# Unread matrix products on TensorE in the drains of two feed-forwards, an output projection and a join

## The chip, the cores and the metric

The kernel runs on one core of a Trainium2 chip. The metric is the device time of one execution in microseconds (us), lower is better. Where a stretch of the trace is named, its times count from the start of the profiled span.

## The reference, cut to what matters

One token sequence (16 meta tokens and 1024 tokens of 1024 features) goes through two blocks. The first has two layers, a pooling mixer and a windowed attention, each followed by a SwiGLU feed-forward; the second has a gated branch, a recurrent branch and an output projection.

```
hs = hs + rms_norm(mix, norm_mix_post[layer])
h = rms_norm(hs, norm_ffn_pre[layer])
hs = hs + rms_norm(swiglu(h, w_gate_up[layer], w_down[layer]), norm_ffn_post[layer])
...
o = jnp.concatenate([out_a, out_b], axis=-1) @ w_out
x = _layer_norm(ALPHA * x + gate * o, ln_g, ln_b, LN_EPS)
```

Every large product is computed as three TensorE products of rounded halves (high by high, high by low, low by high), so each stage needs its input both as a high part, XH, and as a low part, XL, with features on the partitions. The weights are split the same way, on ScalarE (high) and VectorE (low), as they land.

## The kernel before, in words

The program is a row of stages. Each stage is a block in which every engine runs its own list of instructions in order; a stage begins when all five engines have left the one before. Four places are touched.

**The two feed-forwards** (`strassen_ffn`, names f0 and f1). After the down projection's steps, the last four steps are computed tile by tile (128 tokens at a time), so that the four last token tiles (LATE: 5 to 8 in f0, whose tile 0 is the meta tokens, and 4 to 7 in f1) finish one after the other. Each goes through a `Tail`: ScalarE squares and sums (L582), VectorE scales by the norm (L590, L592, L593) and adds the residual (L596); TensorE turns the tile into feature-major form (`Tail.tensor`; L706 in f0, a product with a diagonal matrix, 16 instructions a tile; L708 in f1, 8 transposes a tile); ScalarE makes XH of it (in f1 first a modulation of 8 pieces, L624, then L627; in f0 L627) and VectorE makes XL (L670). This goes on when TensorE has no products left, and is called the drain here. TensorE's list ends with the main products (L1618 to L1620) and then `for t in LATE: tail.tensor(pe, t)` (L1681, L1682), where each turn waits until its tile is there (semaphore xn in f0, x in f1). The last tile is turned in two halves. ScalarE's and VectorE's lists for the drain are written out by hand in a loop over k (0 to 5): ScalarE squares tile k, then makes the high part of an earlier tile. ScalarE also issues the store of each tile to the residual in DRAM.

**The attention's output projection** (`project_tokens`, name w_o, Tail p2). TensorE makes tile t of the second half of the columns and turns tile t - 3 (LAG) in between. After the last product it turns tiles 5, 6 and 7 (L2038, L2039; L708, 8 transposes a tile), each as soon as VectorE has made its normed rows p2xn (L689). The next stage is f1, which starts with products (L1513 to L1515) on weights that are fetched ahead.

**The join of the recurrent output** (`join_stage`). For eight tiles TensorE turns four 128 x 128 pieces (L3418) into one of two buffers, ScalarE makes XH (L3428) and VectorE XL (L3439); every second tile they also make XH and XL of one gate row (L3426, L3436). TensorE waits before tile t for the low part of tile t - 2. The last stage, the output projection w_out, follows: TensorE works over the input features k in order, four token tiles at once, and waits for each pair of weight rows to be fetched and split (L1944, L1977).

`project_tokens` also makes w_in_a, the stage behind f1, whose first weights (k = 0) are fetched ahead and whose next (k = 1) VectorE splits at L1974; in both, four token tiles are worked on at once for each k, 12 products. The stage behind f0 is w_q, products L1869 to L1871.

Of the kernel before, what the change touches and what calls it, by code (L numbers as in the profile page):

```python
# [10 lines left out]
P = 128  # L11
# [4 lines left out]
NT = SEQ // P  # L16
# [699 lines left out]
def strassen_ffn(b, fetch, name, layer, off, NS, make_tail, first_gain):  # L716
# [16 lines left out]
    with b.stage() as ctx:  # L733
        ps = b.ps(ctx, name + "ps", [P, 8, 512])
# [14 lines left out]
        ring = b.sb(ctx, name + "ring", [P, R, 4, 512], f32r)  # L749
# [12 lines left out]
        def cache(j):  # L762
# [6 lines left out]
        s = {n: b.sem(ctx, name + n) for n in ("r0", "chi", "clo", "cls", "sv", "sh", "sl", "t", "hi", "lo", "prod", "cp", "c", "g1", "g2", "h", "chain",  # L769
                                               "hs", "mt", "first", "zs", "ad", "sum_a", "sum_b", "h2", "l2", "pd", "ev", "acc", "last", "meta", "strips", "msum", "mout")}  # L770
# [7 lines left out]
        bank_a, bank_b = ((4, 5, 6, 7), (0, 1, 2, 3)) if off else ((0, 1, 2, 3), (4, 5, 6, 7))  # L778
# [134 lines left out]
        with nc.Block() as block:  # L913
# [597 lines left out]
            def _(pe):  # L1511
# [163 lines left out]
                for t in range(4):  # L1675
                    for n in range(LAST, len(steps)):
                        if t == 0:
                            pe.wait_ge(s["l2"], split_at[n + 1])
                        mm = tile(n, t, bank_a[t], False, n == len(steps) - 1)
                    mm.then_inc(s["pd"], 1)  # L1680
                for t in LATE:  # L1681
                    tail.tensor(pe, t)  # L1682

class Guest:
# [189 lines left out]
                    guest.tensor(pe, M)  # L1875

def project_tokens(b, fetch, name, weights, parts, small, evac, on_act=False, slots=2, raws=3, make_tail=None, order=None, side=None, ready_split=False):

# [1 line left out]
    order = order or list(range(parts))  # L1883
    LAG = 3
    BEGIN = 1 if ready_split else 0
    with b.stage() as ctx:
        raw = b.sb(ctx, name + "raw", [P, raws, 2, 512])
        wH = b.sb(ctx, name + "wH", [P, slots, KC, 512], f32r)
        wL = b.sb(ctx, name + "wL", [P, slots, KC, 512], f32r)
        pr = b.ps(ctx, name + "pr", [P, 4, 512])  # L1890
# [6 lines left out]
        with b.nc.Block() as block:  # L1897
# [104 lines left out]
            @block.tensor  # L2002
            def _(pe):
                def product(c, t, k):
                    u = c * NT + t
                    if u >= 4 and k == 0:
                        pe.wait_ge(s["out"], u - 3)
                    o = pr[:, u % 4]
                    xh, xl = (x[:, k, P * t:P * (t + 1)] for x in (b.XH, b.XL))
                    wh, wl = wH[:, c % slots, k], wL[:, c % slots, k]  # L2010
                    if c == 0 and k < BEGIN:
                        wh, wl = b.first_high[:, :], b.first_low[:, :]
                    pe.matmul(o, xh, wh, start=(k == 0), stop=False)  # L2013
                    pe.matmul(o, xh, wl, start=False, stop=False)  # L2014
                    last = pe.matmul(o, xl, wh, start=False, stop=(k == KC - 1))  # L2015
                    if k == KC - 1:
                        last.then_inc(s["unit"], 1)
                    elif k % 2 and t == NT - 1 and c + slots < parts:
                        last.then_inc(s["left"], 1)

                for c in range(parts):
                    for k in range(KC):
                        if c == 0 and k == 0:
                            if not ready_split:
                                pe.wait_ge(s["lo"], 1)
                        elif k % 2 == 0 or c == 0 and k == 1:
                            pe.wait_ge(s["lo"], c * NP + k // 2 + 2 - BEGIN)
                        for t in range(4 if c == 0 else 1):
                            product(c, t, k)
                    for t in range(4 if c == 0 else 1, NT):  # L2030
                        for k in range(KC):
                            product(c, t, k)
                        if tail and c == parts - 1 and t >= LAG:
                            tail.tensor(pe, t - LAG)
                        if side and c == parts - 1:
                            side.tensor(pe, t)
                if tail:
                    for t in range(NT - LAG, NT):  # L2038
                        tail.tensor(pe, t)  # L2039

class BiasTable:
# [318 lines left out]
def layer1_mixer(b, residual_out, x1, ada_rows, bias_table):  # L2361

    ins = b.ins
    with b.stage() as ctx:
        KT = b.sb(ctx, "KT", [P, KVH, P * (NT + 1)])
        V = b.sb(ctx, "V", [P, NT + 1, P])

        QT = b.sb(ctx, "QT", [P, KC, SEQ])
        bias_rows = b.sb(ctx, "bias_rows", [P, HEADS, 2 * P])
        sinks = b.sb(ctx, "sinks_rows", [P, HEADS])  # L2370
        with b.stage() as c2:
            VT = b.sb(c2, "VT", [P, P * (NT + 1)])
            bq = b.sb(c2, "bq", [P, KC])
            bq8 = b.sb(c2, "bq8", [P, KC])
            bk = b.sb(c2, "bk", [P, 1])
            bv = b.sb(c2, "bv", [P, 1])
            gq = b.sb(c2, "gains_q", [P, KC])
            gkv = b.gains_kv
            s_bq = b.sem(c2, "q_bias")
            all_tokens = SLICES_SEQ + [(SEQ, META)]  # L2380
            chunks = [(ins["w_k"].rearrange("(k p) f -> p k f", p=P), all_tokens, gkv[:, :]),
                      (ins["w_v"].rearrange("(k p) f -> p k f", p=P), all_tokens, gkv[:, :])]
            chunks += [(ins["w_q"][0][m], SLICES_SEQ, gq[:, :]) for m in range(KC)]
            kvg = KeyValueGuest(b, c2, KT, VT, V)
            bias = BiasGuest(b, c2, bias_table.table, bias_rows, sinks)
            bias.end = len(chunks)
            ada = AdaGuest(b, c2, ada_rows, len(chunks) - 1)

            def evac(act, m, n, c0, w, bank, _, u):

                cols = slice(P + c0, P + c0 + w) if c0 < SEQ else slice(PAD, P)
                if m == 0:
                    act.activation(KT[0:HD, 0, cols], bank[0:HD], ACT.Identity, bias=bk[0:HD]).then_inc(kvg.kv, 1)
                    act.activation(KT[HD:P, 1, cols], bank[HD:P], ACT.Identity, bias=bk[HD:P]).then_inc(kvg.kv, 1)
                    act.wait_ge(kvg.kv, 2 * n + 2)
                    return None
                if m == 1:
                    act.activation(VT[:, cols], bank, ACT.Identity, bias=bv[:, :]).then_inc(kvg.kv, 1)
                    act.wait_ge(kvg.kv, kvg.keys + n + 1)
                    return None  # L2400
                if m == 2 and n == 0:
                    act.activation(bq8[:, :], bq[:, :], ACT.Copy, scale=HD ** -0.5).then_inc(s_bq, 1)
                    act.wait_ge(s_bq, 1)

                return act.activation(QT[:, m - 2, c0:c0 + w], bank, ACT.Identity, bias=bq8[:, m - 2:m - 1], scale=HD ** -0.5)
            small = [(gq[:, :], ins["gains_q"]),
                     (bq[:, :], ins["b_q"]), (bk[:, :], ins["b_k"]), (bv[:, :], ins["b_v"])]
            project_features(b, lambda sp: b.fetch_first(sp, ins["w_o"][0][0:P, 0:512]), "w_q_", chunks, small, evac, guests=(kvg, bias, ada), ready_split=True)
        attention_stage(b, KT, V, QT, bias_rows, sinks)
    with b.stage() as ctx:  # L2410
        bo = b.sb(ctx, "bo", [P, D])
        project_tokens(b, lambda sp: fetch_gate(b, sp, 1), "w_o_", ins["w_o"][0], 2, [(bo[:, :], rows_of(ins["b_o"][0]))],
                       lambda dve, c, t, bank: dve.tensor_tensor(b.Y[:, t, 512 * c:512 * (c + 1)], bank, bo[:, 512 * c:512 * (c + 1)], ALU.add),
                       raws=2, make_tail=lambda c2, ready: Tail(
                           b, c2, "p2", TILES_SEQ, lambda t: residual_out[META + P * t:META + P * (t + 1), :], x1,
                           ins["norm_mix_post"][1], ins["norm_ffn_pre"][1], ready=ready, sole=True, junk=b.Y[:, NT]))

# [986 lines left out]
def join_stage(b, PB, a):  # L3404
# [2 lines left out]
    gate = PB[:, 12:16]  # L3407
    with b.stage() as ctx:
        tp = b.ps(ctx, "join_tp", [P, 2, 4, P])
        s_tp, s_h, s_l, s_gh, s_gl = (b.sem(ctx, "join_" + n) for n in ("tp", "h", "l", "gh", "gl"))  # L3410
        with nc.Block() as block:
            @block.tensor
            def _(pe):
                for t in range(NT):
                    if t >= 2:
                        pe.wait_ge(s_l, t - 1)
                    for c in range(4):
                        mm = pe.transpose(tp[:, t % 2, c], a[:, t, P * c:P * (c + 1)], b.ident[:, :])  # L3418
                    mm.then_inc(s_tp, 1)

            @block.scalar
            def _(act):
# [181 lines left out]
```

## Time and profile before

| what | value |
|---|---|
| median of 3 runs | 2633.77 us |
| lowest and highest of them | 2633.71 and 2639.34 us |
| the profiled execution's own time | 2630.95 us |
| its span, first to last instruction | 2628.9 us |
| TensorE busy, share of the span | 94% |
| mean granted TensorE clock | 0.971 |

The profile shows one execution. A row of its timeline gives the start, the duration, the engine, the line, the operation, what it writes and reads, its size and how many of its kind run in a row; in brackets stands how long the engine sat idle before it, and whose work ended that.
### The profile page before, as it was taken

Reading aid. Unit: us, or ns where it says so; the run is one execution under the profiler, and the core shown is the slowest. Engines: PE = TensorE matmul, PEld = TensorE weight load, DVE = VectorE, ACT = ScalarE, POOL = GpSimd, SP = SyncE. Lnnn points to the kernel's source line nnn. Section 1 sums busy time; section 2 is a strip of 40 time slices with the busy share of each in tenths; the row PEclk is TensorE's granted clock in tenths of the full one; section 3 lists DMA queues with packets and bytes.
Section 4 is the critical chain, followed back from the end, with each engine's and each line's share of the span. In section 5 each row is a group of like instructions: output and inputs, shape, how many; then the busy total and the mean of one; then the engine's idle time right before and its main releaser. Section 6 shows DMA issues by size and latency. Waiting matters only on the chain. (4 is left out here: it accounts for less than half of the span.)

```text
span 2628.9 us, 49816 instructions
## 1 busy us (share of the span) xinstructions
PE 2459.6 (94%) x20273; PEld 2055.6 (78%) x20273; DVE 1495.8 (57%) x2156; ACT 1017.3 (39%) x1779; POOL 189.0 (7%) x192
## 2 busy tenths in 40 slices
PE   9899999999999999989999999997999997777778
PEld 8889999988887766768888888885777776777556
DVE  6855555546874456387655654685244643544366
ACT  6433323344563189153333333457223412333331
POOL 2000000000000045000000000000000000222100
PEclk9899999999999999989999999998999997999879
DMA  6423333357745400332222326862212122000132
GB/s 190 113 82 136 123 113 129 103 193 243 255 142 180 155 3 2 120 132 77 102 102 100 108 92 216 274 228 99 84 29 96 41 72 70 4 4 5 59 116 96
DMA packets 135602, 294.85 MB, mean 112 GB/s; under 512 B 20501, under 2 KB 28982, under 8 KB 133886
## 3 DMA queue, kind: packets, MB, share of 16 engines
q1 hardware_dynamic: 131648, 278.61, 32.0%
q10 hardware_dynamic: 3776, 13.70, 1.4%
q8 instruction: 132, 2.16, 0.3%
q14 instruction: 46, 0.38, 0.0%
HBM read 220.74 MB, written 70.92 MB: 111 GB/s over the span
## 5 line engine op out<-in xcount | busy, mean ns | idle before, releaser
L1618 PE MATMUL f1ps<-f1ring 128*128 128x512 f32 x308 | 120.5, 391 | 2.6 <-DVE f1ring L1428 1.8
L1618 PE MATMUL f0ps<-f0ring 128*128 128x512 f32 x308 | 121.1, 393 | 0.0
L1619 PE MATMUL f0ps<-f0ring 128*128 128x512 f32 x308 | 120.6, 391 | 0.0
L1620 PE MATMUL f0ps<-f0ring 128*128 128x512 f32 x308 | 120.5, 391 | 0.0
L1620 PE MATMUL f1ps<-f1ring 128*128 128x512 f32 x308 | 119.9, 389 | 0.0
L1619 PE MATMUL f1ps<-f1ring 128*128 128x512 f32 x308 | 119.9, 389 | 0.0
L1513 PE MATMUL f0ps<-b1XH,f0highE 128*128 128x260 f32 x384 | 111.3, 290 | 4.1 <-DVE f0lowE L1272 4.1
L1869 PE MATMUL w_in_b_pr<-b1XH,w_in_b_wH 128*128 128x512 f32 x272 | 110.5, 406 | 3.4 <-DVE w_in_b_wL L1818 3.4
L1515 PE MATMUL f0ps<-b1XH,f0lowE 128*128 128x260 f32 x384 | 109.7, 286 | 0.0
L1514 PE MATMUL f0ps<-b1XL,f0highE 128*128 128x260 f32 x384 | 109.7, 286 | 0.0
L1513 PE MATMUL f0ps<-b1XH,Y_rounded 128*128 128x260 f32 x384 | 108.9, 284 | 0.0
L1515 PE MATMUL f0ps<-b1XH,Y_rounded 128*128 128x260 f32 x384 | 108.4, 282 | 0.0
L1514 PE MATMUL f0ps<-b1XL,Y_rounded 128*128 128x260 f32 x384 | 108.3, 282 | 0.0
L1870 PE MATMUL w_in_b_pr<-b1XL,w_in_b_wH 128*128 128x512 f32 x272 | 108.0, 397 | 0.0
L1871 PE MATMUL w_in_b_pr<-b1XH,w_in_b_wL 128*128 128x512 f32 x272 | 108.0, 397 | 0.0
L3043 DVE TENSOR_TENSOR XX<-XX,inv_ps 128x512 f32<-128x512 f32 (+1 forms) x80 | 50.6, 632 | 90.7 <-PE inv_ps L3190 90.4
L1329 DVE TENSOR_TENSOR Y_rounded<-Y,Y_rounded 128x1024 fp32r<-128x1024 f32 x80 | 87.1, 1088 | 21.1 <-ACT Y_rounded L1094 18.8
L1513 PEld LDWEIGHTS f0ps<-b1XH,f0highE 128*128 128x128 f32 x384 | 73.6, 192 | 13.0 <-issue 7.7
L1513 PE MATMUL f1ps<-b1XH,f1highE 128*128 128x512 f32 x192 | 76.7, 399 | 3.2 <-DVE f1lowE L1272 3.2
L2328 POOL TENSOR_TENSOR probs<-probs,attn_rden 128x512 f32<-128x512 f32 x64 | 66.4, 1039 | 175.3 <-DVE attn_rden L2314 175.2
L2306 DVE CUSTOM_DVE_ANT_0 logits<-qk,bias_rows,attn_less_sinks 128x256 f32<-128x256 f32 x128 | 56.8, 482 | 39.0 <-PE qk L2259 38.9
L1094 ACT ACTIVATE Y_rounded<-Y 128x1024 fp32r<-128x1024 f32 x80 | 73.7, 947 | 12.0 <-DVE Y L1317 12.0
(557 smaller groups left out, 7460.7 us busy)
## 6 DMA issues: line engine op xcount, KB each, us to landing
f0hidden<-f0tm SPq DMA_DIRECT2D x74, 256.0 KB, 4.9
f1hidden<-f1tm SPq DMA_DIRECT2D x74, 256.0 KB, 3.0
f0ring_plain<-f0hidden SPq DMA_DIRECT2D x55, 256.0 KB, 3.2
f1ring_plain<-f1hidden SPq DMA_DIRECT2D x55, 256.0 KB, 3.2
b1XH_plain<-in_w_down SPq DMA_DIRECT2D x48, 256.0 KB, 4.6
Y<-in_w_ada SPq DMA_DIRECT2D x8, 1536.0 KB, 6.8
Y<-in_w_gate_up SPq DMA_DIRECT2D x44, 256.0 KB, 2.9
Y<-in_w_gate_up SPq DMA_DIRECT2D x22, 512.0 KB, 3.3
```

Of the source, the lines that this page charges most:

```text
L1094: act.activation(high[par][:, PIECES_HI[n]], raw[par][:, PIECES_LO[n]], ACT.Copy).then_inc(s["hi"], 1)
L1329: dve.tensor_tensor(low[par][:, PIECES_LO[n]], raw[par][:, PIECES_LO[n]], high[par][:, PIECES_HI[n]].bitcast(f32), ALU.subtract).then_inc( ...
L1513: pe.matmul(o, wh, xh, start=first, stop=False, skip_group_check=True)
L1514: pe.matmul(o, wh, xl, start=False, stop=False, skip_group_check=True)
L1515: return pe.matmul(o, wl, xh, start=False, stop=last, skip_group_check=True)
L1618: pe.matmul(o, ah, bh, start=fresh, stop=False, skip_group_check=True)
L1619: pe.matmul(o, ah, bl, start=False, stop=False, skip_group_check=True)
L1620: return pe.matmul(o, al, bh, start=False, stop=last, skip_group_check=True)
L1869: pe.matmul(o, wh, xh, start=(k == 0), stop=False)
L1870: pe.matmul(o, wh, xl, start=False, stop=False)
L1871: last = pe.matmul(o, wl, xh, start=False, stop=(k == KC - 1))
L2328: pool.tensor_tensor(pr[:, i, :, 0:2 * P], pr[:, i, :, 0:2 * P], share, ALU.mult).then_inc(s["pn"], 1)
```

## The change

TensorE runs further products whose results nobody reads. In both feed-forwards, after the main products, TensorE first waits for the semaphore last (VectorE has read tile 0 of the four banks, which the unread products then overwrite), and runs 8 products of 128 x 512 before each of the four turns and 8 more after the last, 40 in all. In the output projection of the attention (warm=10), TensorE waits until VectorE has emptied bank 0 and runs 10 products after each of the last three turns, 30 in all. In the join, TensorE waits before tile 3 for the low part of the first gate row (so that the gate's high part is there), and runs 2 products after the turn of each of the tiles 3 to 6 and 6 after tile 7, 14 in all; they write a PSUM tile of their own. The other users of `project_tokens` keep warm=0.

```diff
@@ strassen_ffn, tensor @@
                     mm.then_inc(s["pd"], 1)
+                pe.wait_ge(s["last"], 1)
                 for t in LATE:
+                    for i in range(8):
+                        pe.matmul(ps[:, bank_a[0]], ring[:, 0, 2, 0:P], ring[:, 0, 3], start=True, stop=True, skip_group_check=True)
                     tail.tensor(pe, t)
+                for i in range(8):
+                    pe.matmul(ps[:, bank_a[0]], ring[:, 0, 2, 0:P], ring[:, 0, 3], start=True, stop=True, skip_group_check=True)
@@ project_tokens, tensor @@
                 if tail:
+                    if warm:
+                        pe.wait_ge(s["out"], parts * NT - 3)
                     for t in range(NT - LAG, NT):
                         tail.tensor(pe, t)
+                        for i in range(warm):
+                            pe.matmul(pr[:, 0], b.XH[:, 0, 0:P], wH[:, (parts - 1) % slots, 0], start=True, stop=True)
@@ layer1_mixer @@
-                       raws=2, make_tail=lambda c2, ready: Tail(
+                       raws=2, warm=10, make_tail=lambda c2, ready: Tail(
@@ join_stage @@
         tp = b.ps(ctx, "join_tp", [P, 2, 4, P])
+        idle = b.ps(ctx, "join_idle", [P, 512])
...
                     if t >= 2:
                         pe.wait_ge(s_l, t - 1)
+                    if t == 3:
+                        pe.wait_ge(s_gl, 1)
                     for c in range(4):
                         mm = pe.transpose(tp[:, t % 2, c], a[:, t, P * c:P * (c + 1)], b.ident[:, :])
                     mm.then_inc(s_tp, 1)
+                    if t >= 3:
+                        for i in range(2 if t + 1 < NT else 6):
+                            pe.matmul(idle[:, :], b.XH[:, 0, 0:P], b.XH[:, 4, 0:512], start=True, stop=True)
```

## Rows read from the trace of the kernel before

**Rows 1.** The page: busy time by engine, and the granted clock in 40 slices.

```profile
PE 2459.6 (94%) x20273; PEld 2055.6 (78%) x20273; DVE 1495.8 (57%) x2156; ACT 1017.3 (39%) x1779; POOL 189.0 (7%) x192
...
PEclk9899999999999999989999999998999997999879
```

**Rows 2.** Windows: us, then busy time (instructions) by engine, granted clock, DMA share, GB/s.

```profile
1170.40:1179.70 9.30, 9.30 (x42) 7.52 (x41) 8.04 (x5) 3.27 (x4) 0.00 (x0) 1.00 0.21 81
1839.94:1845.90 5.96, 5.96 (x14) 4.70 (x15) 0.80 (x2) 1.69 (x2) 0.05 (x1) 0.50 0.80 231
1166.50:1170.10 3.60, 3.57 (x8) 2.81 (x9) 1.16 (x3) 0.83 (x2) 0.00 (x0) 0.50 0.89 278
2524.50:2528.50 4.00, 3.94 (x9) 3.14 (x10) 0.70 (x2) 0.63 (x1) 0.00 (x0) 0.50 0.78 247
```

**Rows 3.** Timeline of the drain of f0 and the start of w_q.

```profile
787.37 1.95 PE L706 MATMUL f0ps<-p1xn,Y 128*128 128x128 f32 x16
...
789.35 1.02 ACT L627 ACTIVATE b1XH<-f0ps 128x1024 fp32r<-128x1024 f32 x1 [1.49 <-PE f0ps L706]
...
794.93 5.32 PE L706 MATMUL f0ps<-p1xn,Y 128*128 128x128 f32 x32 [2.94 <-DVE p1xn L684]
...
796.22 0.29 DVE L684 TENSOR_SCALAR p1xn<-identity,p1st 128x128 f32<-128x128 f32 x1
...
799.55 2.42 DVE L670 TENSOR_TENSOR b1XL<-f0ps,b1XH 128x1024 fp32r<-128x1024 f32 x3 [3.04 <-ACT b1XH L627]
...
803.04 0.48 PE L1869 MATMUL w_q_pr<-b1XH,first_high 128*128 128x512 f32 x1 [2.80 <-PEq L194]
```

**Rows 4.** Timeline of the drain of w_o.

```profile
1156.26 1.97 PE L708 MATMUL p2tp<-identity,p2xn 128*128 128x128 f32 x8 [5.39 <-DVE p2xn L689]
...
1158.79 1.60 PE L708 MATMUL p2tp<-identity,p2xn 128*128 128x128 f32 x8 [0.56 <-DVE p2xn L689]
...
1162.23 1.10 PE L708 MATMUL p2tp<-identity,p2xn 128*128 128x128 f32 x8 [1.84 <-DVE p2xn L689]
...
1163.55 1.29 DVE L670 TENSOR_TENSOR b1XL<-p2tp,b1XH 128x512 fp32r<-128x512 f32 x2 [0.25 <-ACT b1XH L627]
```

**Rows 5.** Windows of one us each: as in rows 2.

```profile
1153.00:1154.00 1.00, 0.00 (x0) 0.00 (x0) 0.90 (x2) 1.00 (x2) 0.00 (x0) 0.52 0.00 0
1159.00:1160.00 1.00, 1.00 (x6) 1.00 (x6) 0.68 (x1) 1.00 (x2) 0.00 (x0) 0.57 0.00 0
1163.00:1164.00 1.00, 0.33 (x3) 0.09 (x1) 0.75 (x2) 1.00 (x2) 0.00 (x0) 0.64 0.00 0
```

**Rows 6.** Timeline of the drain of f1 and the start of w_in_a.

```profile
1817.20 1.91 PE L708 MATMUL f1ps<-identity,Y 128*128 128x128 f32 x16
1818.33 2.90 ACT L624 ACTIVATE p3xn<-f1ps,p3shift,p3scale 128x128 f32<-128x128 f32 x8 [5.37 <-PE f1ps L708]
...
1826.48 1.97 PE L708 MATMUL f1ps<-identity,Y 128*128 128x128 f32 x8 [7.37 <-DVE Y L596]
...
1828.54 2.90 ACT L624 ACTIVATE p3xn<-f1ps,p3shift,p3scale 128x128 f32<-128x128 f32 x8 [0.55 <-PE f1ps L708]
...
1836.72 0.69 DVE L670 TENSOR_TENSOR b1XL<-p3xn,b1XH 128x512 fp32r<-128x512 f32 x1 [1.36 <-ACT b1XH L627]
...
1839.94 0.76 PE L2013 MATMUL w_in_a_pr<-first_high,b1XH 128*128 128x512 f32 x1 [6.71 <-PEq L194]
...
1843.40 0.69 DVE L1974 TENSOR_TENSOR w_in_a_wL<-w_in_a_raw,w_in_a_wH 128x512 fp32r<-128x512 f32 x1 [5.99 <-ACT w_in_a_wH L1936]
```

**Rows 7.** Timeline of the join and the start of w_out.

```profile
2516.51 1.97 PE L3418 MATMUL join_tp<-identity,Y 128*128 128x128 f32 x8 [0.56 <-DVE b3XL L3439]
...
2518.52 0.60 ACT L3428 ACTIVATE b3XH<-join_tp 128x512 fp32r<-128x512 f32 x1 [0.26 <-PE join_tp L3418]
...
2521.24 1.28 DVE L3439 TENSOR_TENSOR b3XL<-join_tp,b3XH 128x512 fp32r<-128x512 f32 x2
...
2532.74 0.50 PE L2013 MATMUL w_out_pr<-w_out_wH,b3XH 128*128 128x512 f32 x1 [0.49 <-DVE w_out_wL L1977]
```

More of the change, by code:

```diff
@@ L1875, in _, with project_tokens @@
                     guest.tensor(pe, M)
-def project_tokens(b, fetch, name, weights, parts, small, evac, on_act=False, slots=2, raws=3, make_tail=None, order=None, side=None, ready_split=False):
+def project_tokens(b, fetch, name, weights, parts, small, evac, on_act=False, slots=2, raws=3, make_tail=None, order=None, side=None, ready_split=False, warm=0):
     order = order or list(range(parts))
```

## The prediction

> **What bounds the kernel now.** I read the page first: TensorE is busy for 94% of the span, and its granted clock is 1.00 nearly everywhere [rows 1]. So time is lost where TensorE has nothing to do and where its clock is down. The change works on four such places, so I then read a timeline and the clock in short windows at each. The reader should see three things. First, what a low clock costs: at clock 1.00 some 40 products of 512 columns start in 9.30 us, one each 0.232 us, and at 0.50 it is 14 in 5.96 us, one each 0.426 us [rows 2]. Second, how often a stage starts at 0.50: three of the four stages behind the changed places do, w_in_a with 14 slow products, f1 with 8 and w_out with 9 [rows 2]; w_q after f0 starts fast (its first product lasts 0.48 us, that of w_in_a 0.76) [rows 3, 6]. Third, that a drain is a chain through three engines in which ScalarE waits for TensorE's turns: 1.49 us in f0 [rows 3], 5.37 and 0.55 us in f1 [rows 6], 0.26 us in the join [rows 7]. Whatever stands in TensorE's list ahead of such a turn can lengthen that chain.
>
> The most that faster starts could return is the slow products' excess: 5.96 - 14 x 0.232 = 2.7 us for w_in_a, 3.60 - 8 x 0.232 = 1.7 us for f1, 4.00 - 9 x 0.232 = 1.9 us for w_out.
>
> **The change part by part.** All 124 products are additions; nothing is removed. Their nearest rows are the products of the same shape and kind: 0.232 us each at the full clock, 0.426 at half [rows 2]. The added waits are free: tile 0 of the last four was read by VectorE, bank 0 of w_o emptied, and the gate row split before TensorE comes there; TensorE's own turns are what is queued behind them.
>
> *f0.* TensorE turns tile 5 from 787.37 to 789.3, and ScalarE is waiting for it (1.49 us) [rows 3]. Eight products in front are 8 x 0.232 = 1.9 us, all exposed: tile 5 is turned by 791.2, and ScalarE and VectorE, which work on in the order of their lists, hand over tiles 7 and 8 some 1.9 us later: the diagonal of tile 8, made at 796.22, comes at about 798.1. Now TensorE: tile 6 follows after 8 more products (until 794.9), 8 more end at 796.8, tile 7 takes 1.9 (16 turns at full clock, row one) until 798.7, 8 more until 800.6, and tile 8 until 802.5, where it was 800.2. Before, tiles 7 and 8 took 5.32 us for what takes 3.9 at the full clock [rows 3]; the products hold the clock up, so 1.4 us return, and they are in this sum already. VectorE's last piece ends 1.9 to 2.3 us later. The last 8 products end at 804.4, against VectorE's old end at 799.55 + 2.42 = 801.97: no engine enters the next stage before TensorE is done, so **+2.4 us**. w_q started at full clock already, so it returns nothing. Bounds: 0 (if the turns gained cover all), 3.8 (16 products exposed).
>
> *w_o.* The products stand behind the turns here, so the idle 5.39 us ahead of tile 5 stays, and tile 5 is turned at half clock, 1156.26 to 1158.23 [rows 4]. The clock had gone down at 1153 and came up at about 1159.9 [rows 5]. The ten products behind it start at 1158.23: 1.6 us of them slow (4 products), the other 6 in 1.4 us, so tile 6 is turned from 1161.3, not 1158.79, until 1162.3. Ten more end at 1164.6, and tile 7, ready at 1162.23 as before, starts 2.4 us late. VectorE's end goes from 1163.55 + 1.29 = 1164.84 to 1167.2; TensorE turns tile 7 until 1165.7 and its last ten end at 1168.0, which is 3.2 us behind the old end. In return f1 starts at full clock, as TensorE has been idle for only some 1.7 us: -1.7 us. Together **+1.5 us**. Bounds: -1.7 (all products hidden), +10.2 (all at half clock and nothing returned, worked out under rival D).
>
> The clock's behaviour needs care here. Between 1156.26 and 1159.9 TensorE ran transposes alone, and the clock rose [rows 5]; the products only add to that. The Trainium skill says otherwise (TensorE: Matmul & The Clock Gate, Part 4, PE-mode transpose): the full clock does not engage for transposes, as they don't count as the engine's work in the same way. By this rule the products in w_o alone raise the clock, as long after 1158.23 as it took after 1156.26, so four or five more of them run slow and w_o gets about 0.9 us worse, 7.2 us in all instead of 6.3. The trace disagrees with it, and I go by the trace; a later rise is the mild form of rival D.
>
> *f1.* Turns of tiles 4 and 5 start at 1817.20, and ScalarE has waited 5.37 us when it starts on tile 4 at 1818.33; from there to the end its list is nearly full, with one wait of 0.55 us [rows 6]. Eight products in front of tile 4 are again 1.9 us of pure delay. Those in front of tile 5 (turned by 1822.9, while ScalarE is with tile 4 until 1820.2 + 2.9 = 1823.1 in the first of its steps alone) and of tile 6 are hidden. Tile 6 is ready at 1828.3; TensorE has then been idle since 1824.8, 3.5 us. In w_o the clock fell some 2.1 us after the last turn [rows 4, 5] (the 5.39 us there end at 1156.26), so I take it as down again: tile 6 is turned in 1.97 us as before, the eight behind it end about when tile 7 is there. The last eight end near 1837 to 1838, before VectorE's end (1836.72 + 0.69 + 1.9 = 1839.3). The stage ends as before by the store of the last tile, 2.5 us behind VectorE. TensorE is idle for over 3 us before w_in_a, so I expect its start at half clock again and nothing returned: **+1.9 us**. Even with a fast start, the second weights are split only at 1843.40 + 0.69 = 1844.1, 4.1 us in, when twelve fast products have taken 2.8: of 2.7 us at most some 1.2 come back. Bounds: -1.2 - 0.6 = -1.8 (that return, the wait of 0.55 gone, the eight hidden) and +3.9 (tile 7 also held up by eight slow ones, less what was idle).
>
> *Join.* Two products after each turn from tile 3. At half clock they are 0.85 us; before tile 4 TensorE had 0.56 us to spare [rows 7], so +0.3 there, and the pair before tile 5 comes on ScalarE's path, which waited 0.26 us at 2518.52. If the clock comes up by then, the pair costs 0.46 less what the four faster turns behind it give back; I take **+0.5 us**, between 0 and +1.3. The last six end before VectorE's 2521.24 + 1.28 = 2522.5 or close to it. w_out may then start fast, but returns nothing: its TensorE waits at 2532.74 for weights split at L1977 [rows 7], a fetch counted from the stage's start, and 1.9 us saved before that only lengthen the wait.
>
> **Sum.** 2.4 + 1.5 + 1.9 + 0.5 = 6.3 us. The profiled execution took 2630.95 us (span 2628.9 and 2.05 around it), 2.8 us under the median of 2633.77; the same steps on the median give 2640.1.
>
> **The rivals.**
> *A, the forecast:* products in front of turns lengthen three drains by more than one faster start returns, +6.3 us, 2640.1.
> *B, the products pay:* they fit where TensorE is idle and every start is fast. For it speak the idle times of 5.39 and 7.37 us [rows 4, 6]; against it that neither is where the first eight or ten products stand. It gives -1.7 (f1) - 1.2 (w_in_a) - 0.6 (f1's drain) - 1.0 (f0's turns) = -4.5, 2629.3.
> *C, nothing shows:* what the drains lose, the starts (w_in_a by chance fast as well) return, within 2 us: 2633.8.
> *D, the slower side:* in w_o the clock stays at half through all thirty products. Its place is the stretch from 1158.23; each ten then cost 4.3 us, tile 7 ends at about 1170.8 and TensorE at 1175.0, 10.2 us behind the old end, and f1 starts slow or a bit faster. With the rest 2.4 + 10.2 + 1.9 + 1.3 = 15.8, 2649.6. It decides if the clock, which came up 3.6 us after the first turn, does not come up within the first ten; half of it (one group of ten slow) gives about 2644. For it speaks that the clock fell again at 1163 right behind a turn [rows 5].
>
> **Chances.** A 0.55, B 0.14, C 0.16, D 0.15. A measurement of this kernel can tell about 0.3% from no change, 7.9 us. Beyond 2641.7 lie most of D and the upper part of A (its terms are each good to about 1.5 us): 0.22. Below 2625.9 lies nearly nothing, as even B ends at 2629.3: 0.03. The rest is 0.75. The range goes from 2631.5 (into C, half of B left out) to 2646 (half of D).
>
> **What would show it.** In the changed profile: f0's tile 5 turned 1.9 us later after the last main product, w_q's start 2.4 us later from there; in w_o the gap of 5.4 us unchanged, tile 7 some 2.4 us later behind tile 5, f1's first products 0.232 apart; in f1 ScalarE's wait of 5.37 grown to 7.2, w_in_a's first products still 0.426 apart; the wait at w_out's third weight pair grown. I am wrong if ScalarE's waits don't grow (B), if w_in_a starts fast with no wait behind, or if the products in w_o are 0.426 apart throughout (D).

## The result and the profile after

The changed kernel takes 2637.75 us (median of 17 runs) against 2633.71 us (17 runs) of the one before: ratio 1.0021, with a 95% interval of 1.0012 to 1.003, or 5.5 us (3.2 to 7.9); the two medians alone are 4.0 us apart. Measured again in a later group of runs, the ratio was 1.0031 (1.0017 to 1.0046). The forecast was 2640.1 us, 6.3 us more than before: right in direction, and within the interval in size.

The page of the profile after shows more work on TensorE at a slightly higher clock (0.977 against 0.971, [rows 1]) and a span that is 4.3 us longer.

```profile
span 2633.2 us, 50065 instructions
...
PE 2484.7 (94%) x20397; PEld 2073.7 (79%) x20397; DVE 1495.8 (57%) x2156; ACT 1017.7 (39%) x1779; POOL 189.9 (7%) x192
...
PEclk9899999999999999999999999999999997999889
```

So the change does what its words say, the clock is up more often, and the time is longer. Where it went is read from the starts of fixed instructions in both traces (us between them):

| stretch | before | after | difference |
|---|---|---|---|
| f0's last main product to w_q's first | 15.90 | 18.16 | +2.26 |
| w_o's last product to f1's first | 17.27 | 20.45 | +3.18 |
| f1's first to its last main product | 650.43 | 648.68 | -1.75 |
| f1's last main product to w_in_a's first | 22.98 | 24.77 | +1.79 |
| w_in_a's first to its last product | 144.90 | 143.79 | -1.11 |
| w_in_b's first to its last product | 212.15 | 213.31 | +1.16 |
| w_in_b's last product to the join's first turn | 310.29 | 308.15 | -2.14 |
| join's first turn to w_out's first product | 13.53 | 13.75 | +0.22 |
| w_out to the end | 104.34 | 104.45 | +0.11 |
| the start to f0's last main product, and w_q's first to w_o's last product | 1133.36 | 1133.95 | +0.59 |

The touched places, f1's start with them, give 2.26 + 3.18 - 1.75 + 1.79 + 0.22 = 5.7 us. The rest is what differs from one execution to the next: the stretch behind w_in_b, which the change doesn't touch, took between 300.2 and 310.3 us in the thirteen profiles of this study. The 3.75 us between w_in_a and w_in_b are the same in both, and the sum of all rows here is 4.3 us.

**f0's drain.** The timeline of the changed kernel's f0 answers to [rows 3] (L1684 and L1687 are the unread products):

```profile
787.68 1.98 PE L1684 MATMUL f0ps<-f0ring 128*128 128x512 f32 x8
...
789.50 1.95 PE L706 MATMUL f0ps<-p1xn,Y 128*128 128x128 f32 x16
...
791.20 2.07 PE L1684 MATMUL f0ps<-f0ring 128*128 128x512 f32 x8
791.48 1.03 ACT L627 ACTIVATE b1XH<-f0ps 128x1024 fp32r<-128x1024 f32 x1 [3.30 <-PE f0ps L706]
...
798.35 0.28 DVE L684 TENSOR_SCALAR p1xn<-identity,p1st 128x128 f32<-128x128 f32 x1
798.86 2.09 PE L1684 MATMUL f0ps<-f0ring 128*128 128x512 f32 x8
...
800.79 1.95 PE L706 MATMUL f0ps<-p1xn,Y 128*128 128x128 f32 x16
...
802.50 2.08 PE L1687 MATMUL f0ps<-f0ring 128*128 128x512 f32 x8
...
805.62 0.47 PE L1874 MATMUL w_q_pr<-b1XH,first_high 128*128 128x512 f32 x1 [1.04 <-PEq L194]
```

ScalarE's wait for the first turn grew from 1.49 to 3.30 us, by 1.81 us, where eight products at 0.232 us are 1.86. At the end the diagonal of tile 8 is there at 798.6, but its turn starts at 800.79, because eight unread products stand in front. All turns run at full clock now, 1.95 us a tile, where two tiles took 5.32 before; it isn't enough.

**w_o's drain** (answers to [rows 4]; L2048 are the unread products), and its clock by windows:

```profile
1159.16 1.94 PE L708 MATMUL p2tp<-identity,p2xn 128*128 128x128 f32 x8 [5.40 <-DVE p2xn L689]
...
1160.75 3.73 PE L2048 MATMUL w_o_pr<-w_o_wH,b1XH 128*128 128x512 f32 x10
...
1164.32 1.04 PE L708 MATMUL p2tp<-identity,p2xn 128*128 128x128 f32 x8
...
1168.31 2.58 PE L2048 MATMUL w_o_pr<-w_o_wH,b1XH 128*128 128x512 f32 x10
...
1172.56 0.50 PE L1513 MATMUL f1ps<-b1XH,f1highE 128*128 128x512 f32 x1 [1.67 <-DVE f1lowE L1272]
```

```profile
1155.00:1156.00 1.00, 0.00 (x0) 0.00 (x0) 0.96 (x2) 0.97 (x3) 0.00 (x0) 1.00 0.00 0
1158.00:1159.00 1.00, 0.00 (x0) 0.00 (x0) 1.00 (x2) 0.35 (x2) 0.00 (x0) 0.50 0.54 217
...
1162.00:1163.00 1.00, 1.00 (x3) 0.74 (x3) 0.81 (x1) 1.00 (x2) 0.00 (x0) 0.50 0.00 0
1163.00:1164.00 1.00, 1.00 (x5) 0.84 (x4) 0.83 (x3) 0.49 (x3) 0.00 (x0) 0.85 0.00 0
```

The idle 5.4 us ahead of tile 5 is untouched, tile 5 is turned at half clock, and the first ten products meet the half clock for most of their 3.73 us (it rises at 1163.30); then all is fast, and f1 starts fast.

**f1's drain and the start of w_in_a** (answers to [rows 6]):

```profile
1821.47 1.98 PE L1684 MATMUL f1ps<-f1ring 128*128 128x512 f32 x8
...
1824.42 2.90 ACT L624 ACTIVATE p3xn<-f1ps,p3shift,p3scale 128x128 f32<-128x128 f32 x8 [7.18 <-PE f1ps L708]
...
1832.58 1.97 PE L708 MATMUL f1ps<-identity,Y 128*128 128x128 f32 x8 [3.71 <-DVE Y L596]
...
1834.65 2.90 ACT L624 ACTIVATE p3xn<-f1ps,p3shift,p3scale 128x128 f32<-128x128 f32 x8 [0.54 <-PE f1ps L708]
...
1846.01 0.76 PE L2018 MATMUL w_in_a_pr<-first_high,b1XH 128*128 128x512 f32 x1 [5.70 <-PEq L194]
```

ScalarE's first wait went from 5.37 to 7.18 us. TensorE was idle for 3.71 us before tile 6, whose turns take 1.97 us as before, at half clock, and ScalarE's wait of 0.54 us stayed. That tile 6 met the half clock was close: the clock fell at 1832.31, 0.27 us before it (in r2, below, 0.08 us after its start). The products at the end finish more than five us before w_in_a, which starts at half clock in either kernel.

In w_out TensorE's wait for the third pair of weight rows grew from 0.49 us [rows 7] to 0.93, as the prediction had said.

### The profile page after: what moved, and what is told of

The parts are those of the page before. It is cut to its first block and busy times, and to the rows that moved or that the text cites. A ratio compares the mean times of both kernels' runs of the same rounds, so it can differ in the third digit from the quotient of the medians.

```text
span 2633.2 us, 50065 instructions
## 1 busy us (share of the span) xinstructions
PE 2484.7 (94%) x20397; PEld 2073.7 (79%) x20397; DVE 1495.8 (57%) x2156; ACT 1017.7 (39%) x1779; POOL 189.9 (7%) x192
```

## The experiments

Eleven runs were made of eight further kernels and the changed one, in groups (p, q and r) that share a chip. Each total is compared with the kernel before on its own chip; the doubled kernel (q4) has a profile alone. The stretches are all compared with the one trace of the kernel before, which is from the first measurement. Totals scatter by some 3 us from one execution to the next, so the verdict on a part rests on its stretch in the trace, measured as in the table above. In all the edits, "unread(n)" stands for a loop of n products like those of the change.

**Each place alone.** The products of one place are kept, the others have a count of 0. The added waits of the feed-forwards and the join stay.

```diff
# p1: f0 only          p2: w_o only        p3: f1 only        p4: join only
-for all four places: as in the change
+f0: unread(8) x 5     w_o: 10, 10, 10     f1: unread(8) x 5  join: 2 x 4 and 6
+all others: unread(0)
```

> The unread products of f0's drain alone. My theory (products ahead of a turn in TensorE's list lengthen the drain): from the start of the last main product of f0 to the first product of w_q 18.2 us instead of 15.9 before (+2.3), everything else as before, total +2.3 us. Rival (the products fill idle time, and the change's cost comes from elsewhere, such as other clock phases in the recurrence): 15.9 to 16.2 us in the drain, total within 0.5 us.

> The unread products of w_o's drain alone. My theory: from tile 5's turn to the first product of f1 13.4 us instead of 10.3 (+3.1), then f1's first products 0.232 us apart, which shortens the stretch from there to f1's last main product by 1.7; total +1.4 us. Rival (the fast start returns nothing, because f1's first weights set the pace): the stretch over f1 unchanged, total +3.1 us.

> The unread products of f1's drain alone. My theory: from the last main product of f1 to the first product of w_in_a 24.8 us instead of 23.0 (+1.8), w_in_a starting at clock 0.50 in either case; total +1.8 less at most 1.3 for a shorter slow start. Rival (they hold the clock up for w_in_a): first products of w_in_a 0.232 us apart, total +0.6 us or less.

> The unread products of the join alone. My theory: from the join's first turn to w_out's first product 13.7 to 13.8 us instead of 13.5 (+0.2), w_out's wait for its second pair of weight rows unchanged at 0.9 us or more; total +0.3 us. Rival (w_out's start gets fast and that shortens the last stage): total -1.0 us or lower.

| kernel | f0 to w_q | w_o to f1 | f1 to w_in_a | join to w_out | ratio of totals (95%) |
|---|---|---|---|---|---|
| before | 15.90 | 17.27 | 22.98 | 13.53 | |
| p1, f0 only | 18.16 | 17.98 | 22.99 | 13.47 | 1.0029 (1.0016 to 1.0041) |
| p2, w_o only | 15.91 | 20.54 | 22.98 | 13.78 | 1.0008 (0.9998 to 1.0017) |
| p3, f1 only | 15.90 | 17.42 | 24.77 | 13.79 | 1.0006 (0.9995 to 1.0017) |
| p4, join only | 15.80 | 17.98 | 23.00 | 14.09 | 1.0009 (0.9999 to 1.0019) |
| after, all | 18.16 | 20.45 | 24.77 | 13.75 | 1.0021 (1.0012 to 1.003) |

Each drain's delay appears where its products are: 2.26, 3.27 and 1.79 us, as in the changed kernel. The added waits cost nothing: f0's stretch is 15.80 to 15.91 us in p2, p3 and p4, which have the wait without the products. One stretch differs without products of its own: w_o's is 17.98 us in p1 and p4, 0.71 more than before. There the clock stayed at half through all three turns, where before it rose during the second [rows 4]. p1:

```profile
1164.77 1.97 PE L708 MATMUL p2tp<-identity,p2xn 128*128 128x128 f32 x8 [5.36 <-DVE p2xn L689]
1167.29 1.97 PE L708 MATMUL p2tp<-identity,p2xn 128*128 128x128 f32 x8 [0.56 <-DVE p2xn L689]
1170.73 1.97 PE L708 MATMUL p2tp<-identity,p2xn 128*128 128x128 f32 x8 [1.47 <-DVE p2xn L689]
```

```profile
1161.40:1173.40 12.00, 5.90 (x24) 4.70 (x24) 10.20 (x13) 7.15 (x13) 0.00 (x0) 0.50 0.11 44
```

So w_o's delay is 2.6 to 3.3 us, by which of these executions it is compared with. The join's price is not settled: join-only has 14.09, but p2 and p3, which have none of its products, show 13.78 and 13.79, as the changed kernel does, and p1 13.47; between executions the stretch varies by as much as the effect (13.33 to 13.81 us in the nine profiles without these products, 13.43 to 14.09 in the four with them). p2's f1 starts at full clock, but from its first to its last main product it takes 649.99 us against 650.43 before, 0.4 less where I had expected 1.7, and the total does not tell 1.4 from 3.1 us; what a fast start of f1 returns is read from all profiles together, further down. In p4 w_out's first 3 us have a mean clock of 0.54, so its rival's fast start didn't come about; its wait for weights was 0.19 us, where I had expected 0.9 or more. The totals of p2, p3 and p4 fit the traces; that of p1, 7.6 us for a stretch of 2.3, did not, and was measured again (r3).

**The first group taken away.**

```diff
 for t in LATE:
-    unread(8)
+    unread(0 if t == LATE[0] else 8)
     tail.tensor(pe, t)
 unread(8)
```

> The change without the eight products ahead of the first turn of each feed-forward's drain; all others stay. My theory: they were pure delay. From f0's last main product to w_q 16.3 us (18.16 with the change, 15.9 before), from f1's to w_in_a 23.0 us (24.77 and 22.98), total 3.6 us below the changed kernel, about 2 us above the one before. Rival (what costs is the number of products, wherever they stand): each drain gets shorter by a fifth of its excess, 0.4 us, total 0.8 us below the changed kernel.

The stretches became 16.32 us in f0 and 23.16 us in f1, as against 18.16 and 24.77; the theory said 16.3 and 23.0, the rival some 17.8 and 24.4. Two groups of eight cost 3.5 of the 4.1 us that both feed-forwards' drains had lost. ScalarE's wait for tile 4 in f1 is back at what it was in [rows 6]:

```profile
1821.16 2.90 ACT L624 ACTIVATE p3xn<-f1ps,p3shift,p3scale 128x128 f32<-128x128 f32 x8 [5.37 <-PE f1ps L708]
```

The total is 1.0008 (0.9998 to 1.0017) of before. By luck this profile has what the others lack, a fast start of w_out. Its windows, 3 us each from the first product:

```profile
2521.65:2524.65 3.00, 3.00 (x13) 2.44 (x14) 0.69 (x1) 0.63 (x1) 0.00 (x0) 1.00 0.77 277
2524.65:2527.65 3.00, 2.85 (x13) 1.97 (x11) 0.00 (x0) 0.62 (x1) 0.00 (x0) 1.00 0.98 372
2527.65:2530.65 3.00, 1.25 (x5) 1.05 (x6) 2.40 (x2) 2.46 (x3) 0.00 (x0) 1.00 0.37 122
```

TensorE is fast from the first product and then busy for only 1.25 us of the third window: what it gained it waits for the next weights, 1.90 us here where it was 0.49 before.

```profile
2529.40 0.50 PE L2019 MATMUL w_out_pr<-w_out_wH,b3XH 128*128 128x512 f32 x1 [1.90 <-DVE w_out_wL L1983]
```

From w_out's start to the end it is 103.95 us, as against 104.34 before, 0.4 us of the 1.9. Even that is within the scatter: the twelve profiles with a slow start have 103.8 to 104.5 us.

**Sixteen instead of eight** at each place of both feed-forwards, none in w_o and the join.

```diff
-unread(8)
+unread(16)
```

> Sixteen instead of eight products at each place of both feed-forwards, none in w_o and the join. My theory: in f0 each group lies on TensorE's path, so the stretch from its last main product to w_q goes from 18.16 to about 27.4 us (5 x 1.86); in f1 only the first group does, 24.77 to 26.1 us, since the clock now holds up to tile 6 and ScalarE's wait of 0.54 us there goes. Rival (every group costs alike in both): f1's stretch above 32 us.

Measured: 26.76 us in f0 (27.4 expected) and 26.18 us in f1 (26.1 expected). In f0 five more groups of eight cost 8.6 us, so that each, at 1.7 us, lies on TensorE's path. In f1 five more cost 1.4: the first is paid, the others lie in idle time. The rival's 32 us are far off. f1's timeline shows the second half of the theory too, tile 6 now turned at full clock and ScalarE without its wait:

```profile
1844.18 3.88 PE L1685 MATMUL f1ps<-f1ring 128*128 128x512 f32 x16
...
1848.15 1.09 PE L708 MATMUL f1ps<-identity,Y 128*128 128x128 f32 x8
...
1849.58 2.89 ACT L624 ACTIVATE p3xn<-f1ps,p3shift,p3scale 128x128 f32<-128x128 f32 x8
```

**w_o alone, without the last ten.**

```diff
-warm=10            # 10 behind each of tiles 5, 6 and 7
+warm=(10, 10, 0)
```

> The unread products of w_o's drain alone, without the ten behind the last turn. My theory: TensorE's end no longer sets the stage's end, VectorE's does: from w_o's last main product to f1 19.7 us (20.5 with all thirty, 17.3 before), but TensorE is idle for some 3.4 us before f1 and f1's first products run at clock 0.50 for 3 to 6 us; total +2.4 us. Rival (twenty products are enough to carry the clock over): f1's first products 0.232 us apart, total +0.7 us.

The drain took 19.63 us, as against 20.54 with thirty: TensorE's end had set the stage's end, as my theory said. But f1 started at full clock, against my theory and as the rival had it, although TensorE had been idle for 3.21 us (its first product lasts 0.50 us, a slow one 0.76 to 0.79):

```profile
1167.80 0.50 PE L1513 MATMUL f1ps<-b1XH,f1highE 128*128 128x512 f32 x1 [3.21 <-DVE f1lowE L1272]
```

So the last ten cost 0.9 us and weren't needed in this execution. The total, 1.001 (0.9997 to 1.0024), is as uncertain as the others.

**Products only where TensorE is idle.**

```diff
 # ahead of each of the four turns, and behind the last
-f0: 8, 8, 8, 8, 8         f1: 8, 8, 8, 8, 8
+f0: 0, 0, 10, 0, 4        f1: 0, 0, 28, 12, 26
 # w_o: ahead of tile 5, behind tiles 5, 6 and 7
-0, 10, 10, 10
+20, 5, 8, 6
-join: 2, 2, 2, 2, 6
+none
```

> Unread products only where TensorE is idle, in numbers that end before the next turn is ready: f0 none, none, 10, none ahead of the four turns and 4 behind; w_o 20 ahead of tile 5, then 5, 8 and 6; f1 28 ahead of tile 6, 12 ahead of tile 7, 26 behind; none in the join. My theory: no turn is delayed and all run at clock 1.00. f0's last main product to w_q 14.0 us (15.9 before), w_o's to f1 16.4 (17.27), f1's to w_in_a 22.5 (22.98), f1 and w_in_a starting at clock 1.00, which returns another 1.7 and up to 1.2; total 6 us below the kernel before. Rival (the clock doesn't follow such filling, or VectorE and ScalarE set the ends anyway): drains as before within 0.3 us, total within 2 us of before.

> The same kernel as q2_in_gaps, timed again, since its interval of 0.9981 to 1.0003 left open whether it is faster at all. My theory from its trace: the drains are 1.5, 0.7 and 0.5 us shorter than before, w_in_a's fast start returns about 1 us and f1's up to 1.7, so 3.5 to 5 us below the kernel before, ratio 0.998 to 0.999. Rival (what the drains gain is lost in the stages behind): ratio 0.9995 or more.

The stretches were 14.42, 16.57 and 22.52 us, and 14.42, 16.57 and 22.54 us the second time: 1.5, 0.7 and 0.5 us below before, where I had expected 1.9, 0.9 and 0.5. In w_o the twenty products fill the idle stretch ahead of tile 5, which is then turned at full clock (1.09 us in place of 1.97 [rows 4]):

```profile
1151.37 4.91 PE L2048 MATMUL w_o_pr<-w_o_wH,b1XH 128*128 128x512 f32 x20
...
1156.97 1.09 PE L708 MATMUL p2tp<-identity,p2xn 128*128 128x128 f32 x8 [0.69 <-DVE p2xn L689]
```

w_in_a started at full clock both times, and TensorE then waited 1.00 us (r1: 1.13) for the weights of k = 1, the limit that the prediction had read from [rows 6]:

```profile
1843.59 0.51 PE L2019 MATMUL w_in_a_pr<-w_in_a_wH,b1XH 128*128 128x512 f32 x1 [1.00 <-DVE w_in_a_wL L1980]
```

At about 52 us into the stage it waited for weights again, 1.18 and 1.49 us, where the other profiles have at most 0.41 there. From w_in_a's first to its last product these two took 143.9 and 144.8 us, the eleven with a slow start 143.1 to 144.9: against my theory, the fast start of w_in_a returned nothing that can be read, not even the 1 us that I had expected.

f1 started at full clock in r1; in q2 the clock fell under its running products (windows of one us, the first product at 1166.54):

```profile
1166.00:1167.00 1.00, 0.46 (x2) 0.42 (x3) 0.76 (x2) 0.33 (x2) 0.00 (x0) 1.00 0.22 73
1167.00:1168.00 1.00, 1.00 (x5) 0.82 (x4) 0.00 (x0) 0.15 (x1) 0.00 (x0) 0.67 0.94 234
1168.00:1169.00 1.00, 1.00 (x3) 0.72 (x3) 0.42 (x1) 0.64 (x2) 0.00 (x0) 0.50 0.97 316
```

The ratios are 0.9992 (0.9981 to 1.0003) and 0.9995 (0.9985 to 1.0005), 2.1 and 1.3 us below the kernel before. I had expected 6 us, then 3.5 to 5; the second ratio meets the bound of r1's rival, that the stages behind lose what the drains gain, and w_in_a is one that gave nothing. Both ratios lie below 1 and neither excludes it: that this version is faster than the kernel before isn't shown. Against the changed kernel it is clear: on the same chip that had 1.0031 (1.0017 to 1.0046), and the intervals do not meet.

**The change and f0-only again.** The two kernels as they were, on r1's chip.

> The changed kernel itself, on the chip on which r1 and r3 run. My theory: about 5.5 us above the kernel before (ratio 1.0021 as at first); drains from trace 18.2, 20.4 and 24.8 us. Rival (the first measurement was of that chip alone): ratio within 0.0007 of 1.

> The same kernel as p1_f0_only, timed again: its ratio of 1.0029 (some 7.6 us) was more than the 2.3 us that its drain lost in the trace. My theory: chance, as few runs went into it; now 1.0005 to 1.0015, and the drain again 18.2 us. Rival (a delay in f0's drain costs more than itself, by what it moves behind it): again 1.002 or more.

The change repeats: 1.0031 (1.0017 to 1.0046), with 18.15, 21.30 and 24.73 us. f0 only gives 1.0005 (0.9992 to 1.0017), with 18.14 us in the drain: p1's 1.0029 does not repeat, while the stretch does, and I take p1's excess for chance; that it belonged to p1's chip is not excluded. Of the two rivals the one of a delay that costs more than itself is thus not supported.

w_o's 21.30 us, 0.85 more than in the first profile, come from the clock: it rose later, and all of the first ten products ran slow. q1, which has the same thirty products, had 21.21 us for the same reason.

```profile
1165.48 1.94 PE L708 MATMUL p2tp<-identity,p2xn 128*128 128x128 f32 x8 [5.41 <-DVE p2xn L689]
1167.07 4.59 PE L2048 MATMUL w_o_pr<-w_o_wH,b1XH 128*128 128x512 f32 x10
1171.48 1.05 PE L708 MATMUL p2tp<-identity,p2xn 128*128 128x128 f32 x8
```

## Why the prediction was right, point by point

- **f0, +2.4 forecast:** 2.26 measured, and between 2.24 and 2.26 in all four profiles with these products. The first group was pure delay, and tile 8's turn behind unread products came as written; the doubling confirmed that each group is on the path.
- **w_o, drain +3.2 and start -1.7:** 3.18 and, over f1, -1.75 in the pair of profiles. That both came so near is partly luck, since w_o's drain was 20.5 to 21.3 us in the four profiles with all thirty products and 17.3 to 18.0 in the six without any. In the six profiles whose f1 started fast all through, f1 took 649.3 us on the mean, in the six with a slow start 651.1 (each group spreads over 1.3 to 2.2 us), so the return is about 1.9 us. The reason given for the fast start failed as a rule: I had it hang on the idle time of 1.7 us. It was fast after 3.2 us idle (q3), and the clock fell in the stage after 1.8 us idle (q2). So the idle time alone doesn't decide; what does was not tried. That TensorE's last group would set the stage's end was right (0.9 us).
- **The clock rising by transposes alone:** the trace of before had shown it [rows 5], against the sentence of the Trainium skill (TensorE: Matmul & The Clock Gate, Part 4, PE-mode transpose) that they don't engage the full clock. In the changed kernel it rose at about 1163.3, 4.1 us after the first turn, not 3.6, and in r2 near 1171.5, 6.0 us after. So the mild form of rival D did occur in r2 and q1, at 0.85 and 0.76 us. These two late rises alone would fit the page's sentence too, as products ran there; the rise in the kernel before, with no product in it, does not. Nor do transposes always raise the clock: of the six profiles without products in w_o it rose 3.6 to 4.0 us after the first turn in four (before, p3, q4, r3), and in two (p1, p4) it was still at half when all three turns were done. What sets the moment of the rise was not tried.
- **f1, +1.9 forecast:** 1.79, 1.79 and 1.75. Only the first group is paid, tile 6 was turned at half clock again after 3.71 us idle (by a margin of 0.27 us), and w_in_a started slow.
- **w_in_a, nothing returned:** it was 1.1 us shorter in this pair of profiles, because the slow start was 3.4 us long instead of 6.0. That is more likely the length's own scatter than an effect of the change: without products in f1 it was 6.0, 3.1, 4.0, 3.1, 5.4 and 5.8 us (before, p1, p2, p4, q3, r3), with those of the change, fewer or more 3.4, 3.5, 5.8, 3.3 and 3.8 us (after, p3, q1, q4, r2); where they were cut to fit the gaps it was 0 (q2, r1), and yet the stage was no shorter than the others'. The prediction's bound of 1.2 us, read from the second weights alone, was too high: later weights set the pace as well.
- **Join, +0.5:** 0.2 in this pair, and smaller than what the stretch varies. It is the term that was oversized, if it is anything. That w_out's start returns nothing holds within the scatter of 0.7 us; q1's fast start was followed by a wait of 1.90 us.
- **Sum:** 6.3 forecast, 5.7 from the touched places, 5.5 (3.2 to 7.9) from the totals. The total's interval is too wide to test the terms; the drains' stretches do that. Rival B falls by the drains; even with the products placed in the gaps its gain isn't shown. Rival C falls by the interval, rival D by the fast second and third tens.

## What to carry to other kernels

Filler work on an engine with a list in order costs its full length wherever something that is ready, or will be before it ends, stands behind it: put it where the trace shows an idle stretch, count it so that it ends before the release, and put none ahead of an instruction that another engine is already waiting for. Before paying for a fast start, look at what the next stage waits for: of f1's slow start nearly all came back, of w_in_a's nothing that could be read, of w_out's at most 0.4 us, since there the weights' arrival sets the pace. Filler behind the last real work can set the end of the stage (0.9 us in w_o).

## What the runs showed of the hardware

The start of a stage at half clock is not of fixed length. The untouched stage w_in_b shows it in its first 10 us, in the order before, after, r1:

```profile
1988.60:1998.60 10.00, 10.00 (x36) 7.98 (x37) 2.34 (x4) 1.89 (x3) 0.00 (x0) 0.83 0.83 267
```

```profile
1993.50:2003.50 10.00, 9.95 (x31) 7.98 (x32) 2.31 (x4) 1.82 (x3) 0.00 (x0) 0.70 0.65 208
```

```profile
1987.30:1997.30 10.00, 10.00 (x43) 8.09 (x44) 2.36 (x4) 1.90 (x3) 0.00 (x0) 1.00 0.84 267
```

A mean clock of 0.83, 0.70 and 1.00 is 3.4, 6.0 and 0 us at half clock, and the stage's products took 212.15, 213.31 and 210.59 us. All thirteen profiles fall into these three kinds: 0 us at half clock and 210.6 us (r1), 2.8 to 3.4 us and 211.9 to 212.2 us (nine), 6.0 to 6.2 us and 213.3 to 213.4 us (after, q2, r2). So each us at half clock costs about 0.45 us here. TensorE is idle for the same 3.36 us before w_in_b's first product in all thirteen, so the idle time doesn't decide between them; what does was not tried. Such a start thus adds 1 us and more of scatter: a gain of that size in one profile is no proof.
